# Five small moves in the front of a decoder block: inverse blocks signalled singly, squares on ScalarE, an earlier turn, a split sum, a later product

**Trace summary.** One profiled execution on the slowest core, in us unless ns is written; L12 is line 12 of the kernel. 1 busy time (PEld: TensorE's weight loads), 2 busy tenths in 40 slices (PEclk: granted clock), 3 DMA queues, 4 the chain that ended last, 5 costly groups with the idle time before them and its releaser, 6 DMA issues.

```text
span 1296.1 us, 14572 instructions
## 1 busy us (share of the span) xinstructions
PE 1242.0 (96%) x5600; PEld 557.3 (43%) x5600; DVE 374.4 (29%) x1059; ACT 284.3 (22%) x560; POOL 45.9 (4%) x99
## 2 busy tenths in 40 slices
PE   9999999999999999999999999999989999999997
PEld 8887456644453333333333333333333333333332
DVE  4676815565432112111121111211111111211111
ACT  3231121343121122111222112211111221211112
POOL 3030110110000000000000000000000000000000
PEclk8999989999999999999999999999999999999999
DMA  7673523275669999999999999999999999999996
GB/s 238 142 226 93 183 81 130 83 290 202 256 269 378 428 429 429 429 429 429 429 429 429 428 428 429 428 429 428 428 429 429 429 429 428 428 428 428 428 429 271
DMA packets 57756, 453.11 MB, mean 350 GB/s; under 512 B 10664, under 2 KB 10792, under 8 KB 33024
## 3 DMA queue, kind: packets, MB, share of 16 engines
q1 hardware_dynamic: 53552, 447.24, 83.5%
q0 software_dynamic: 1584, 4.74, 1.8%
q10 hardware_dynamic: 2592, 0.79, 0.3%
HBM read 449.21 MB, written 3.15 MB: 349 GB/s over the span
## 4 chain that ended last, share of the span: by engine, by line
PE 64%; DMA 29%; DVE 2%; ACT 2%; SPq 1%; issue 1%; ACTq 0%; DVEq 0%
DMA ring<-in_w_up_dram 23%; PE pb L1537 20%; PE pb L1574 13%; PE pb L1266 11%; PE pb L1256 4%; PE pb L1497 4%; DMA ring<-in_w_in_dram 3%; PE pb L1484 2%; PE pb L1409 2%; PE pb L1242 2%; DMA ring<-in_w_down_dram 2%; PE pb L1491 1%; SPq L384 1%; PE pb L1559 1%; DMA wba<-in_w_in_dram 1%
## 5 line engine op out<-in xcount | busy, mean ns | idle before, releaser
L1537 PE MATMUL pb<-ring,buf_a 128*64 128x512 f32 x2048 | 461.7, 595 | 26.7 <-DMA ring<-in_w_up_dram 26.6
L1537 PEld LDWEIGHTS pb<-ring,buf_a 128*64 128x64 f32 x2048 | 148.4, 137 | 295.0 <-issue 273.3
L1574 PE MATMUL pb<-ring,buf_b 128*64 128x512 f32 x1024 | 227.0, 595 | 8.4 <-ACT buf_b L791 7.1
L1200 DVE TENSOR_SCALAR buf_a<-pb 128x256 f32<-128x256 f32 x64 | 27.0, 422 | 716.8 <-PE pb L1537 716.8
L1266 PE MATMUL pb<-ring 128*128 128x512 f32 x384 | 173.7, 601 | 0.0
L1574 PEld LDWEIGHTS pb<-ring,buf_b 128*64 128x64 f32 x1024 | 70.6, 137 | 142.7 <-issue 123.4
L769 ACT ACT_TABLE_LOAD x32 | 41.1, 1283 | 302.0 <-PE pb L1484 302.0
L1266 PEld LDWEIGHTS pb<-ring 128*128 128x128 f32 x384 | 71.4, 193 | 78.3 <-issue 77.4
L1256 PE MATMUL pb<-ring 128*128 128x256 f32 x384 | 90.1, 390 | 2.0 <-DMA ring<-in_w_in_dram 1.4
L1256 PEld LDWEIGHTS pb<-ring 128*128 128x128 f32 x384 | 73.4, 195 | 12.2 <-issue 1.5
L793 ACT COPY buf_b<-pb 128x512 f32<-128x512 f32 x32 | 18.8, 587 | 222.7 <-PE pb L1574 222.7
(11 more groups left out here) (286 smaller groups left out, 810.4 us busy)
## 6 DMA issues: line engine op xcount, KB each, us to landing
ring<-in_w_up_dram SPq DMA_DIRECT2D x128, 2048.0 KB, 29.7
ring<-in_w_down_dram SPq DMA_DIRECT2D x64, 2048.0 KB, 25.1
ring<-in_w_in_dram SPq DMA_DIRECT2D x18, 2048.0 KB, 8.7
ring<-in_w_o_dram SPq DMA_DIRECT2D x2, 2048.0 KB, 11.8
t_rows<-ring POOLq DMA_DIRECT2D x1, 1536.0 KB, 34.1
xt<-in_x_dram SPq DMA_DIRECT2D x2, 512.0 KB, 3.8
ring<-t_rows POOLq DMA_DIRECT2D x1, 1024.0 KB, 11.7
ring<-in_b_gate_dram POOLq DMA_DIRECT2D x1, 1024.0 KB, 7.2
```

The lines of the kernel that those rows point to most:

```text
L1537: ins = mm(pb[64 * hf:64 * hf + 64, n_, :], xg[:, c, :], slot(m)[:, at_:at_ + 512], start=False, stop=(c == KC - 1), skip_group_check=True)
L1574: ins = mm(pb[64 * hf:64 * hf + 64, 2, :], actT[:, j, hf_in, :], slot(m)[:, at_:at_ + 512], start=(c == 0), stop=(c == KC - 1), skip_group ...
```

**Timings so far.**

| what | value |
|---|---|
| time, median of 3 runs | 1296.54 us (1291.85 to 1298.48) |
| the profiled execution, its own time | 1297.86 us |
| its span, the basis of all shares and positions | 1296.1 us |
| TensorE busy, share of the span | 1242.0 us, 96% |
| VectorE / ScalarE / GpSimd busy | 374.4 / 284.3 / 45.9 us |
| granted TensorE clock, mean | 0.993 |
| chain that ended last | PE 64%, DMA 29% |
| issue of the eight loads of inverse blocks | 163.97 us, over 3.79 us |
| issue of the position-bias rows' store (1536 KB) | landed 34.1 us after issue |
| reduction of the squares of the delta net's output (L1009) | 267.57 us, 2.28 us |
| the scaling at L1068, for the head at 266.06 us | 0.24 us |
| gating product on GpSimd (L552, two of 128x1024) | 286.39 us, 4.65 us |
| first reload of a slab in the expert stage, issued | 393.76 us |

**Reference program.**

```python
proj = rms_norm(x, g_mix) @ w_in              # q,k,v,z of the delta net; q,k,v of attention; two gates
oa = gated_delta_rule(qa, ka, va, beta, g)    # 8 heads, chunks of 128; needs inv(I + A) of each chunk and head
oa = rms_norm(oa, g_delta_out) * silu(za)
qd, kd = rms_norm(qd, q_norm), rms_norm(kd, k_norm)
od = diff_attention(qd, kd, vd, lam, rel_bias)     # 8 heads, two maps of 64 each, T5 position bias
od = rms_norm(od, g_subln) * (1 - lam_init)
mix = sigmoid(gate_a + b_gate[0]) * oa + sigmoid(gate_b + b_gate[1]) * od
x = x + mix @ w_o
x = x + moe_ffn(rms_norm(x, g_ffn), ...)      # top 4 of 32 experts, all experts' weights are read
```

**Patch.**

1. The position-bias rows are stored 32 times instead of 128 times, and read back by four loads of 32 partitions each.
2. The eight loads of inverse blocks signal one semaphore for each token block; "n2" waits for its own four.
3. The squares of the attention queries are computed by ScalarE from PSUM, those of the keys still by GpSimd.
4. The sum of squares of the delta net's output is reduced in two parts ("os"), behind half tiles 26 and 28; its root ("osum") comes behind 30 instead of 28.
5. The product with the gain of the delta net is applied to the output OA instead of the gate gz, and comes when all eight heads' outputs are taken, instead of after the fourth gate product.
6. The two turns of the mix of block 0 ("mt"), and their copies, come behind half tile 46, ahead of the last half projection, instead of behind it.

```diff
+    COPIES = 32
-    put(28, ("osum",))
+    put(26, ("os", 0))
+    put(28, ("os", 1))
+    put(30, ("osum",))
+    put(46, ("mt", 0), ("mt", 1))
...
 (SyncE)
-  sp.dma_start(T0[32 * d:32 * d + 32, b, :, 32 * d:32 * d + 32], ...).then_inc(s_t0, 16)
+  sp.dma_start(T0[32 * d:32 * d + 32, b, :, 32 * d:32 * d + 32], ...).then_inc(s_t0[b], 16)
...
 (GpSimd)
-            pool.dma_start(r_dram.ap(), rowbuf[:, None, 0:384].to_broadcast([8, P, 384])).then_inc(s_t5st, 16)
+            pool.dma_start(r_dram.ap(), rowbuf[:, None, 0:384].to_broadcast([8, COPIES, 384])).then_inc(s_t5st, 16)
-            pool.dma_start(bias5, bass.AP(r_dram, P - 1, [[383, P], [384 * P, H], [1, T]])).then_inc(s_t5, 16)
+            for p in range(0, P, COPIES):
+                pool.dma_start(bias5[p:p + COPIES], bass.AP(r_dram, P - 1 - p, [[383, COPIES], [384 * COPIES, H], [1, T]])).then_inc(s_t5, 16)
-            for i, src in enumerate((qdt, kdt)):
-                if i:
-                    pool.wait_ge(s_red, 1)
-                for j in range(4):
...
+            pool.wait_ge(s_red, 1)
+            for j in range(4):
+                pool.wait_ge(s_pjf, 24 + 4 + j + 1)
+                _, b, n_ = items_b[4 + j]
+                pool.tensor_tensor(sq_c[:, b, 512 * n_:512 * n_ + 512], kdt[...], kdt[...], ALU.mult).then_inc(s_sqp, 1)
-            pool.wait_ge(s_oar, 1)
+            pool.wait_ge(s_oar, 2)
             pool.dma_start(gbias, b_gate.to_broadcast([P, 2, D])).then_inc(s_gbl, 16)
-            pool.wait_ge(s_gm, 4)
+            pool.wait_ge(s_ode, H)
             for b in range(NB):
-                pool.tensor_tensor(gz_h[:, b], gz_h[:, b], gdor[:, None, :].to_broadcast([P, H, P]), ALU.mult).then_inc(s_gd, 1)
+                pool.tensor_tensor(OA_h[:, b], OA_h[:, b], gdor[:, None, :].to_broadcast([P, H, P]), ALU.mult).then_inc(s_gd, 1)
...
 (ScalarE)
+                    if g == QD:
+                        sc.activation(sq_c[:, b, cols], src, ACT.Square).then_inc(s_sqp, 1)
+                elif it[0] == "mt":
+                    mix_taken(0, it[1])
-            for b in range(NB):
-                for n_ in range(2):
-                    mix_taken(b, n_)
+            for n_ in range(2):
+                mix_taken(1, n_)
...
 (VectorE)
-                    if i == 4:
-                        dve.wait_ge(s_gd, 2)
+                elif it[0] == "os":
+                    dve.wait_ge(s_oap, it[1] + 1)
+                    v.tensor_reduce(oss[:, it[1], :], Mt[:, it[1]], AX_X, ALU.add).then_inc(s_oar, 1)
                 elif it[0] == "osum":
-                    dve.wait_ge(s_oap, 2)
-                    v.tensor_reduce(oss, Mt, AX_X, ALU.add).then_inc(s_oar, 1)
-                    dve.wait_ge(s_oar, 1)
+                    dve.wait_ge(s_oar, 2)
                 elif it[0] == "oan":
                     dve.wait_ge(s_gm, 8)
+                    dve.wait_ge(s_gd, 2)
-                        dve.wait_ge(s_t5, 16)
+                        dve.wait_ge(s_t5, 16 * (P // COPIES))
...
 (TensorE)
                 elif it[0] == "n2":
-                    pe.wait_ge(s_t0, 16 * 8)
+                    pe.wait_ge(s_t0[b], 16 * 4)
+                elif it[0] == "mt":
+                    mix_turn(0, it[1])
-            mix_turn(0, 0)
-            mix_turn(0, 1)
             w_o_half(0, 0)
```

More of the change, by code:

```diff
@@ L241, in block_kernel @@
         psG = pb[:, 2:6, :].rearrange("p b (h j) -> p (b h) j", h=4)
-        r_dram = nc.dram_tensor("t5_rows", [8, P, 384], F32)
+        r_dram = nc.dram_tensor("t5_rows", [8, COPIES, 384], F32)
         m_dram = nc.dram_tensor("m_blocks", [64, 1024], F32)
@@ L312, in block_kernel @@
         s_psB, s_psBf = sem("psB_steps_done"), sem("psB_steps_taken")
-        s_mst, s_m32, s_tc, s_tst, s_t0 = sem("m_stored"), sem("m_blocks_loaded"), sem("inverse_blocks_ready"), sem("inverse_stored"), sem("inverse_loaded")
+        s_mst, s_m32, s_tc, s_tst = sem("m_stored"), sem("m_blocks_loaded"), sem("inverse_blocks_ready"), sem("inverse_stored")
+        s_t0 = [sem(f"inverse_loaded_{b}") for b in range(NB)]
         s_tc0 = sem("inverse_blocks_started")
@@ L440, in _ @@
                             q = 32 * b + 8 * d
-                            sp.dma_start(T0[32 * d:32 * d + 32, b, :, 32 * d:32 * d + 32], bass.AP(t_dram, q * 1024, [[32, 32], [1024, 8], [1, 32]])).then_inc(s_t0, 16)
+                            sp.dma_start(T0[32 * d:32 * d + 32, b, :, 32 * d:32 * d + 32], bass.AP(t_dram, q * 1024, [[32, 32], [1024, 8], [1, 32]])).then_inc(s_t0[b], 16)
             for s in range(NEARLY, NSLOT):
@@ L535, in _ @@
             pool.wait_ge(s_off, 1)
-            for i, src in enumerate((qdt, kdt)):
-                if i:
-                    pool.wait_ge(s_red, 1)
-                for j in range(4):
-                    pool.wait_ge(s_pjf, 24 + 4 * i + j + 1)
-                    _, b, n_ = items_b[4 * i + j]
-                    pool.tensor_tensor(sq_c[:, b, 512 * n_:512 * n_ + 512], src[:, b, 512 * n_:512 * n_ + 512], src[:, b, 512 * n_:512 * n_ + 512], ALU.mult).then_inc(s_sqp, 1)
+            pool.wait_ge(s_red, 1)
+            for j in range(4):
+                pool.wait_ge(s_pjf, 24 + 4 + j + 1)
+                _, b, n_ = items_b[4 + j]
+                pool.tensor_tensor(sq_c[:, b, 512 * n_:512 * n_ + 512], kdt[:, b, 512 * n_:512 * n_ + 512], kdt[:, b, 512 * n_:512 * n_ + 512], ALU.mult).then_inc(s_sqp, 1)
             for b in range(NB):
@@ L615, in takeA, with mix_taken @@
                 sc.copy(dst, src).then_inc(s_psAf, 1)
+            def mix_taken(b, n_):
+                act_e.wait_ge(s_mtr, 2 * b + n_ + 1)
+                sc.copy(mixT[:, 4 * n_:4 * n_ + 4, b * P:(b + 1) * P], pb[:, 6 + n_, :].rearrange("p (c t) -> p c t", c=4)).then_inc(s_mixT, 1)
             def take_turned_weights(h):
@@ L721, in _ @@
                     sc.copy(OD_h[:, :, h], pb[:, 7, 256 * (h % 2):256 * (h % 2) + 256].rearrange("p (b j) -> p b j", b=NB)).then_inc(s_ode, 1)
-            def mix_taken(b, n_):
-                act_e.wait_ge(s_mtr, 2 * b + n_ + 1)
-                sc.copy(mixT[:, 4 * n_:4 * n_ + 4, b * P:(b + 1) * P], pb[:, 6 + n_, :].rearrange("p (c t) -> p c t", c=4)).then_inc(s_mixT, 1)
-            for b in range(NB):
-                for n_ in range(2):
-                    mix_taken(b, n_)
+            for n_ in range(2):
+                mix_taken(1, n_)
             def half_squares(b, n_):
@@ L965, in _ @@
                 elif it == ("n2", 0):
-                    dve.wait_ge(s_t0, 16 * 8)
                     for b in range(NB):
+                        dve.wait_ge(s_t0[b], 16 * 4)
                         ins = v.transpose(S0[:, b].rearrange("p h j -> p (h j)"), T0[:, b].rearrange("p h j -> p (h j)"))
@@ L1233, in _, with mix_turn @@
                     nc.tensor.transpose(pb[:, 6, 128:146], rows2[0:18, :], ident[0:18, 0:18]).then_inc(s_ptr, 1)
+            def mix_turn(b, n_):
+                pe.wait_ge(s_mix, 2 * b + n_ + 1)
+                if b:
+                    pe.wait_ge(s_mixT, n_ + 1)
+                else:
+                    pe.wait_ge(s_ode, H)
+                for c in range(4):
+                    ins = nc.tensor.transpose(pb[:, 6 + n_, c * P:(c + 1) * P], OD[:, b, 512 * n_ + c * P:512 * n_ + (c + 1) * P], ident)
+                ins.then_inc(s_mtr, 1)
             def startA(it):
@@ L1387, in _ @@
                     mm(pb[:, 7, o_:o_ + P], aT[h % 2][:, 2], val[0], start=True, stop=True).then_inc(s_od, 1)
[L1389 to L1398, removed]
             def w_o_half(b, n_):
```

**Forecast.** It took full DMA engines from about 405 us to the end as the bound, with TensorE's few gaps deciding the front. Its terms, 4.5 + 3 + 1.6 + 1.4 = 10.5 us, gave 1296.5 to 1286 us, range 1280 to 1293.5 us.

**After the run.** Faster: a run takes 1.0% less time than it did.

With six executions of each, the kernel took 1284.06 us (median; 1283.59 to 1285.92) after the change and 1298.6 us (1291.85 to 1300.25) before; the ratio is 0.9899, 95% interval 0.9877 to 0.9921, which is 10 to 16 us. Nine later executions of the kernel before had a median of 1296.4 us, against which the gain is 12.3 us. The profiled executions have spans of 1296.1 and 1283.8 us, 12.3 us apart.

The account below looks back on a forecast made before the run.

Parts of the forecast that it names:

- What the front saves reaches the end one for one: Expert weight stream, DMA full from about 405 us: TensorE time saved before it starts it earlier and shortens the kernel equally.
- The gap before the inverse blocks: TensorE before the first multiplication with inverse blocks: 2.9 us wait nearly closes, slow matmuls may go; 2 to 6, taken 4.5 us.
- The 1.9 us for the single signals: First multiplication with inverse blocks: waiting for four small loads instead of eight starts it about 1.9 us earlier.
- The 1 to 3 us for the squares: VectorE's substitution before the inverse blocks: ends 1 to 3 us sooner with the four query squares off GpSimd.
- the slow matmuls behind the gap: TensorE at the inverse blocks: sixteen matmuls take 3.76 instead of 1.78 us, the next eight about 1.2 us too long; may go.
- The attention waits: TensorE's 2.6 us of waits for turned attention weights mostly go, plus 1 us of slow matmuls: 3 us.
- The mix turned ahead of the last half projection: TensorE's wait for the turned mix: turning it before the last half projection removes 1.6 us.
- The smaller bias rows: DMA queues around 30 to 65 us: smaller rows free them and remove TensorE's 1.4 us wait for a weight piece.
- The way to the other side: Attention: product holds VectorE, late bank releases stall TensorE 4 us, clock falls, bias loads delay first head; about 1300 us; slower 0.04.
- the first term: TensorE's gap before the first multiplication with inverse blocks and the slow matmuls behind it: 4.5 us of the predicted gain.
- the last term: TensorE's wait for a weight piece, removed by the smaller bias rows: 1.4 us of the predicted gain.

**Why the prediction was right, and where its terms were off.**

The main cause of the 12.3 us between the traces (14.5 us between the medians of six executions each, 12.3 against nine other executions of the kernel before) is that TensorE's waits in the first 350 us went, with the slow matmuls behind them, and that everything behind moved up with it. The first reload of an expert's weight slab moved from 393.76 to 381.22 us. Half of it, 6.07 us, is one place: the first multiplication with the inverted blocks. With both parts that act there undone, the query squares back on GpSimd and one wait for all eight loads, the kernel lost 4.81 us in the trace, and the median of five executions was 4.0 us higher. From the store of the blocks to be inverted to that first reload it took 273.05 us before and 261.57 us after. Undoing the parts of the inverse stage gave back 4.81 of these 11.48 us, undoing those of the attention stage 3.54 us.

- *What the front saves reaches the end one for one.* Right. 12.54 us at the first reload, 12.3 us at the end; in eight traces the time from that reload to the end stayed between 902.3 and 904.1 us. From 450 to 1290 us the DMA share of the kernel before was 0.98 to 1.01.
- *The gap before the inverse blocks: 1.9 us by single signals, 1 to 3 us by taking the query squares off GpSimd, and the slow matmuls behind; 2 to 6 us, taken as 4.5.* The mechanism is right, the size was 6.07 us between the two traces, 4.81 us in the run with both undone. The 1.9 us for the single signals came out: with them alone the gap was 1.09 us, with neither part 3.03 us. The 1 to 3 us for the squares had no row behind it, and VectorE's substitution is in fact 2.3 us shorter without them, 38.06 against 40.38 us. What was sized too low is the slow matmuls behind the gap, 3.2 us in the trace before, of which the 4.5 us counted only a part. Put back one at a time, the squares cost 1.33 us and the wait for all eight loads 1.14 us. The two parts serve the same gap: either brings it from 3 us to about 1 us, and behind such a gap no matmul was slow. On ScalarE each square takes 0.60 us, behind 5 to 7.5 us in which it waited for TensorE, as was forecast.
- *The attention waits, by the split sum and the moved product: 3 us.* Right in size, 3.55 us. With the output sum in one piece alone the kernel lost 0.75 us, with the gating product early again as well 3.54 us, so the product, put back on top of the sum, was the larger part with 2.8 us, where the prediction had it as the smaller. The product alone wasn't put back. In the trace of the kernel before, a part of the product's cost was hidden: TensorE's matmuls ran 1.65 us late behind the wait for the sum, and so it met the delay of the product with one wait of 0.83 us; at full clock that delay cost two, 1.47 and 0.83 us.
- *The mix turned ahead of the last half projection: 1.6 us.* Right, 1.62 us between the traces. This wasn't tried alone.
- *The smaller bias rows remove a 1.4 us wait for a weight piece.* This step isn't shown, and in one run it failed. With the rows stored 128 times again the kernel had no such wait and took 1283.93 us: the piece landed 28.3 us after its issue in place of 17.9, and still 5 us before it was needed. The wait was read from one trace and taken as a property of the kernel. Between the traces before and after it did go, and the store of the blocks came 1.06 us earlier; both have a low clock (granted 0.66) between 25 and 35 us, which that run hadn't. Whether the wait belongs to that clock stays open.
- *The way to the other side: the product, behind all heads, stalls VectorE there, and the four bias loads delay the first head.* It didn't reach TensorE. The product runs at 305.08 us for 4.66 us, and one VectorE step beside it took 2.13 us in place of 0.68, but no wait for a projection bank appears in the trace after. The four loads had landed by about 65 us, and the first head's logits come at 215.6 us.

The sum of 10.5 us is 1.8 us short of the 12.3 between the traces, and that is the first term (4.5 for 6.07) and a little the second (3 for 3.55); the last term, 1.4 us, is one that no run bears out. The forecast also starts from 1296.5 us, the median of three executions; from the 1298.6 us of all six the same sum gives 1288.1 us, where 1284.06 us was measured. A part of the difference between the kernels isn't a gain that can be relied on, as the slow matmuls behind a wait differ between executions. At the inverse blocks they cost 3.2 us in the trace before and 1.6 us behind a gap of the same length in a kernel with both parts undone.

**What to carry to other kernels.**

Where a small serial chain on VectorE decides when a transfer can start, look for GpSimd operations beside it: three of four squares cost it 0.7 to 0.9 us each, and on ScalarE the same squares delayed nothing in the trace. Two remedies for one gap don't add up; undo both together to see what the pair is worth. A wait seen in one execution may be absent in the next, so look at a second trace before counting it; and positions in two traces are compared from a common event near the change and not from the start of the span.

**What the runs showed of the hardware.**

The time to the same early event varied by 4.9 us between executions of the eight kernels, which differ little up to there: the store of the blocks was issued at 120.71, 119.65, 119.21, 117.55, 117.39, 116.54, 116.50 and 115.81 us in eight traces. The first of these is the kernel before, with its wait of 1.4 us. Most of the rest, up to 3.3 us, arises between 23 and 36 us, where TensorE has no wait. Busy windows (engines' us, granted clock, DMA share, GB/s) of the changed kernel and of the one with both the squares on GpSimd and one wait for all eight loads:

```profile
25.00:35.00 10.00, 10.00 (x40) 8.70 (x40) 3.83 (x17) 4.47 (x10) 7.07 (x37) 0.66 0.52 114
```
```profile
25.00:35.00 10.00, 10.00 (x59) 9.15 (x59) 4.74 (x18) 4.74 (x11) 7.04 (x37) 1.00 0.61 154
```

TensorE is busy all through in both and walks the same instructions, and the granted clock is 0.66 in one and 1.00 in the other; 0.66 is a mixture of 1.2 and 2.4 GHz. The 32 matmuls of 128x256 there take 9.65 us in the first and 7.15 us in the second. In both, short matmuls (32 of 128x16) come just before, 4.59 us of them in the first and 3.74 us in the second. The Trainium skill, TensorE: Matmul & The Clock Gate, in "What's actually happening", says that the throttled clock is the default and that activity releases it; that the clock can fall in a stretch that shows as fully busy is seen here.

After a wait the clock didn't always fall either. Behind a wait of 1.73 us the next projection half took 4.92 us in the kernel before and 3.70 us in two kernels with the same wait; behind waits of 0.90 and 1.09 us nothing slow followed; behind 2.87 and 3.03 us slow matmuls followed both times, costing 3.2 and 1.6 us. What decides it within one stretch stays open.
